# Attention scores one step earlier, and the split of the next chunk's input ahead of the last convolution

### What does this kernel compute?

```python
h = rms_norm(x, norm1_g[l])                        # 2048 x 1024
cols = h @ w_in[l]
a = spatial_gating(gelu(cols[..., :1024]), ...)    # gate_u, gate_v
p = sum(conv_w[k] * pp[:, k:k + L] for k in range(3)) + conv_b   # short convolution
x0, x1, v = jnp.split(p, 3, axis=-1)
u = x1 * v                                         # goes to the long convolution
s = einsum('bshd,bmhd->bhsm', q, k) / sqrt(128)    # 4 heads, 256 memory rows
pr = softmax(s); o = einsum('bhsm,bmhd->bshd', pr, v)
```

### What does the change do?

The score tasks S0 to S7 stand one step earlier: S0 comes right behind the last query block, S7 in step 10. TensorE's waits follow: S0 waits for two query heads instead of four, S4 for all, and T0 for the first four normalized tiles, since S4 has been counted by then. The split of h for the next chunk moves from the head of the chunk into the last step of the chunk before: on ScalarE the first piece goes ahead of the copy of the last projection and the other three follow it, on VectorE all four stand ahead of the last short convolution and gating. The first chunk's split stands before the loop, and the last chunk is followed by one that is not used.

```diff
@@ -140,7 +140,7 @@
 AUX3 = 12 * NCH + 64 + 16
 
 FFT_ORDER = [("filter", 0)] + [x for j in range(1, 8) for x in (("filter", j), ("inv", j - 1))] + [("inv", 7)]
-P1_TASKS = {4: "S0", 5: "S1", 6: "S2", 7: "S3", 8: "T0 S4", 9: "T1 S5", 10: "V0 T2 S6", 11: "T3 S7",
+P1_TASKS = {3: "S0", 4: "S1", 5: "S2", 6: "S3", 7: "S4", 8: "T0 S5", 9: "T1 S6", 10: "V0 T2 S7", 11: "T3",
             12: "V1 T4 U0", 13: "T5 U1", 14: "V2 T6 U2", 15: "T7 U3", 16: "V3", 17: "G0", 18: "G1", 19: "G2",
             20: "G3"}
 CONV_ROW = {"x0": 0, "x1": 4, "v": 8}
@@ -947,7 +947,9 @@
             for task, j in tasks(n):
                 if task == "S":
                     if j == 0:
-                        pe.wait_ge(s.pair_done, pairs.step(4))
+                        pe.wait_ge(s.pair_done, pairs.step(4) - 2)
+                    if j == 4:
+                        pe.wait_ge(s.pair_done, pairs.value())
                     pe.wait_ge(s.score_free, score.step() - 1)
                     rows = slice(j % 4 * P, (j % 4 + 1) * P)
                     for hh in range(2):
@@ -956,7 +958,7 @@
                     mm.then_inc(s.score_full, 1)
                 if task == "T":
                     if j in (0, 4):
-                        pe.wait_ge(s.p_ready, score.value())
+                        pe.wait_ge(s.p_ready, score.value(0 if j else -1))
                     pe.wait_ge(s.pt_ready, turned.step() - 1)
                     prob = [b.prob0, b.prob1][j // 4]
                     at = (j // 2 % 2) * MEM + j % 2 * P
@@ -1276,12 +1278,16 @@
     done.n = 8
     main.n = m_of[("pad", 0)]
     pairs.n = 6
+
+    def input_hi(j):
+        act.wait_ge(s.h_in[j], chunk.value(1, 16))
+        act.activation(b.h_hi[:, 2 * j:2 * j + 2, :], b.h_raw[:, j, :].rearrange("p (k c) -> p k c", k=2), ACT.Copy
+                       ).then_inc(s.h_hi_done, 1)
+
+    act.wait_ge(s.block_done, done.value())
+    for j in range(4):
+        input_hi(j)
     with repeat(act, NCH, [(his, 24), (done, 24), (main, 24), (chunk, 1), (pairs, 4), (conv, 12), (nb, 8), (turned, 8), (aux, 12)]):
-        act.wait_ge(s.block_done, done.value())
-        for j in range(4):
-            act.wait_ge(s.h_in[j], chunk.value(1, 16))
-            act.activation(b.h_hi[:, 2 * j:2 * j + 2, :], b.h_raw[:, j, :].rearrange("p (k c) -> p k c", k=2), ACT.Copy
-                           ).then_inc(s.h_hi_done, 1)
         for n, (name, j) in enumerate(P1_STEPS):
             count = 4 if name == "gate_v" else 1
             for _ in range(count):
@@ -1294,6 +1300,8 @@
                 act.activation(b.q_tmp[:, j % 2, :], m, ACT.Copy).then_inc(s.main_free, 1)
             elif name in CONV_ROW:
                 slot = conv.n % 4
+                if n == len(P1_STEPS) - 1:
+                    input_hi(0)
                 act.wait_ge(s.conv_done, conv.value(-min(3, conv.n)))
                 act.activation(b.p_buf[:, slot, 2:2 + CH], m, ACT.Copy).then_inc(s.main_free, 1)
                 conv.step()
@@ -1324,6 +1332,8 @@
             if name == "gate_v":
                 act.wait_ge(s.var_ready, chunk.step())
                 act.activation(b.small[:, 16:20], b.small[:, 12:16], ACT.Sqrt).then_inc(s.vsqrt_done, 1)
+        for j in range(1, 4):
+            input_hi(j)
         aux.step(12)
     act.drain().then_inc(s.phase_end, 1)
     act.wait_ge(s.phase_end, 8)
@@ -1625,15 +1635,20 @@
                 done(ins)
         ins.then_inc(s.p_ready, 1)
 
-    with repeat(dve, NCH, [(los, 24), (link, 84), (main, 24), (chunk, 1), (pieces, 4), (score, 8), (norm, 8), (turned, 8), (aux, 12), (conv, 12)]):
+    def input_lo():
         for j in range(4):
             dve.wait_ge(s.h_hi_done, pieces.step())
             dve.tensor_tensor(b.h_lo[:, 2 * j:2 * j + 2, :], b.h_raw[:, j, :].rearrange("p (k c) -> p k c", k=2),
                               b.h_hi[:, 2 * j:2 * j + 2, :].bitcast(F32), ALU.subtract).then_inc(s.h_split, 1)
+
+    input_lo()
+    with repeat(dve, NCH, [(los, 24), (link, 84), (main, 24), (chunk, 1), (pieces, 4), (score, 8), (norm, 8), (turned, 8), (aux, 12), (conv, 12)]):
         for n, (name, j) in enumerate(P1_STEPS):
             count = 4 if name == "gate_v" else 1
             for _ in range(count):
                 split_lo()
+            if n == len(P1_STEPS) - 1:
+                input_lo()
             before = [w for w in tasks(n - 1) if w[0] == "S"]
             for _, k in before:
                 normalize(k)
```

### Where does the old version spend its time?

How to read it: one execution, slowest core, us unless ns; L and a number is a source line. 1 busy time by engine, 2 the same in 40 slices (tenths; PEclk the granted TensorE clock), 3 DMA queues, 4 the chain that set the end, 5 groups by cost and what they waited for, 6 DMA issues and landing times.

```text
span 3673.4 us, 48564 instructions
## 1 busy us (share of the span) xinstructions
PE 3227.1 (88%) x16957; PEld 2604.5 (71%) x16958; DVE 1845.1 (50%) x2589; ACT 1357.9 (37%) x1942; POOL 283.3 (8%) x400
## 2 busy tenths in 40 slices
PE   4658888888678769999999999647999999999997
PEld 1347777777522368878878888416999999999996
DVE  6336565556402234343433434455666666666774
ACT  3343233323124222332322322413444454454654
POOL 1100100000000010010000100100000010010021
PEclk9779999999859769999999999867999999999998
DMA  3652323232267552252442532613666666667895
GB/s 120 237 206 80 134 79 131 77 131 78 103 219 194 177 213 96 92 199 94 139 154 92 178 115 92 245 62 127 202 213 213 199 210 210 205 200 235 299 303 178
DMA packets 162038, 599.42 MB, mean 163 GB/s; under 512 B 18990, under 2 KB 19566, under 8 KB 156574
## 3 DMA queue, kind: packets, MB, share of 16 engines
q1 hardware_dynamic: 114352, 406.26, 32.6%
q0 software_dynamic: 47568, 191.59, 16.1%
HBM read 495.01 MB, written 104.86 MB: 163 GB/s over the span
## 4 chain that ended last, share of the span: by engine, by line
PE 70%; DMA 11%; DVE 8%; issue 6%; ACT 3%; POOL 1%; POOLq 0%; SPq 0%; DVEq 0%; ACTq 0%
PE psum L843 21%; PE psum L845 21%; PE psum L844 20%; DMA fft_c<-in_fft_tables_dram 2%; DMA hT_scratch<-h_stage 2%; PE psum L1190 1%; DMA acc_scratch<-x_res 1%; PE psum L1170 1%; PE psum L1178 1%; DMA piece<-br_scratch 1%; PE psum L1184 1%; PE psum L1031 1%; ACT w_hi L1206 1%; DMA decay<-in_decay_dram 1%; DMA acc_scratch<-y_t,idx_late 1%
## 5 line engine op out<-in xcount | busy, mean ns | idle before, releaser
L1531 DVE TENSOR_TENSOR w_lo<-w_raw,w_hi 128x1024 fp32r<-128x1024 f32 x664 | 811.4, 1223 | 715.0 <-ACT w_hi L1206 706.9
L1206 ACT ACTIVATE w_hi<-w_raw 128x1024 fp32r<-128x1024 f32 x664 | 697.8, 1052 | 375.7 <-PE psum L845 348.3
L843 PE MATMUL psum<-h_lo,w_hi 128*128 128x512 f32 x1408 | 566.5, 402 | 65.7 <-DVE h_lo L1631 35.0
L843 PE MATMUL psum<-xin_lo,w_hi 128*128 128x256 f32 x2048 | 582.5, 284 | 9.6 <-DVE w_lo L1531 8.0
L845 PE MATMUL psum<-xin_hi,w_lo 128*128 128x256 f32 x2048 | 581.9, 284 | 0.0
L844 PE MATMUL psum<-xin_hi,w_hi 128*128 128x256 f32 x2048 | 579.3, 283 | 0.0
L844 PE MATMUL psum<-h_hi,w_hi 128*128 128x512 f32 x1408 | 562.0, 399 | 0.0
L845 PE MATMUL psum<-h_hi,w_lo 128*128 128x512 f32 x1408 | 561.3, 399 | 0.0
L843 PEld LDWEIGHTS psum<-xin_lo,w_hi 128*128 128x128 f32 x2048 | 389.1, 190 | 10.9 <-DVE w_lo L1531 8.2
L844 PEld LDWEIGHTS psum<-xin_hi,w_hi 128*128 128x128 f32 x2048 | 388.9, 190 | 0.6
L845 PEld LDWEIGHTS psum<-xin_hi,w_lo 128*128 128x128 f32 x2048 | 387.9, 189 | 0.0
(11 more groups left out here) (318 smaller groups left out, 4337.6 us busy)
## 6 DMA issues: line engine op xcount, KB each, us to landing
w_raw<-in_moe_blocks_dram SPq DMA_DIRECT2D x380, 512.0 KB, 4.2
w_raw<-in_p_blocks_dram SPq DMA_DIRECT2D x260, 512.0 KB, 3.5
piece<-br_scratch POOLq DMA_DIRECT2D x30, 512.0 KB, 6.5
hT_scratch<-h_stage POOLq DMA_DIRECT2D x5, 2048.0 KB, 13.7
h_raw<-hT_scratch POOLq DMA_DIRECT2D x20, 512.0 KB, 5.7
piece<-hT_scratch POOLq DMA_DIRECT2D x20, 512.0 KB, 9.0
x_in<-in_x_dram POOLq DMA_DIRECT2D x16, 512.0 KB, 5.4
decay<-in_decay_dram POOLq DMA_DIRECT2D x8, 1024.0 KB, 9.9
```

Source lines behind the costliest of these rows:

```text
L843: pe.matmul(o, a[0], c[1], start=first, stop=False)
L1206: act.activation(b.whi[slot], b.raw[slot], ACT.Copy).then_inc(s.hi_ready, 1)
L1531: dve.tensor_tensor(b.wlo[slot], b.raw[slot], b.whi[slot].bitcast(F32), ALU.subtract).then_inc(s.w_ready, 1)
```

### What were the times without the change?

| what | value |
|---|---|
| median of 3 runs | 3673.65 us (3673.49 to 3677.39) |
| the profiled execution | 3674.96 us, its span 3673.4 us |
| mean granted TensorE clock | 0.931 |
| TensorE busy over the span | 3227.1 us (88%) |
| VectorE, ScalarE busy | 1845.1 us (50%), 1357.9 us (37%) |
| the four chunks | about 265 to 985 us |
| TensorE's waits for `h_lo`, 447 to 628 us | 8.3 us, once |
| TensorE's waits for `prob` (normalized), 447 to 628 us | 8.0 us, twice, the longest 4.8 |
| TensorE's waits for `prob` (exponentials), 447 to 628 us | 2.1 us, twice |

### What did the forecast say?

The prediction took TensorE to set the pace of each chunk, with VectorE and ScalarE rounds pacing the score steps after the change. Seams 27.6 plus scores 16 minus last split 5.7 gave 38 us, so 3636 us; range 3624 to 3648.

### Faster or slower?

Faster: a run takes 1.2% less time than it did.

| | before | after |
|---|---|---|
| median | 3675.2 us (3673.49 to 3677.39, 4 runs) | 3631.89 us (3629.59 to 3636.05, 4 runs) |
| ratio | | 0.9883, 95% interval 0.9866 to 0.9900 |
| span of the profiled execution | 3673.4 us | 3631.3 us |
| TensorE busy | 3227.1 us | 3212.5 us |
| mean granted clock | 0.931 | 0.931 |

The kernel is 43 us faster, 1.2% and clear of the interval. 38.8 of the 42.1 us between the two spans are gained in the stage of the change: the small store behind the last chunk starts at 946.79 us instead of 985.59.

A forecast was written before the change was run, and what follows sets the result against it.

The forecast's parts named there:

- The first piece of h is ready 6.8 us sooner at each seam: Seam between chunks: first h_hi starts near 436.4, TensorE near 438.8 instead of 445.58, 6.8 us sooner.
- No fall of the clock behind the seam, worth 2.4 us each, so three seams are 3 x 9.2 us: Stretch behind each seam: clock stays up, worth 2.4 us; the seams enter the forecast sum with 27.6 us.
- The score waits change place, and 4.0 us a chunk remain, 16 us in all: Score steps: 8.0 us of probability waits per chunk give way to other waits; 4.0 us per chunk gained, 16 in all.
- The two parts add up: Whole change: seam gain of 27.6 us and score gain of 16 us were simply added.
- The unused split behind the last chunk costs 5.7 us: Behind the last chunk: an unneeded split delays VectorE about 5.7 us ahead of the small store, which lies on the chain.
- The sum of 38 us, 3636 us: Whole kernel: 27.6 + 16 - 5.7 = 38 us less, so 3636 us, range 3624 to 3648.

### Why the total was right, and which step was not

**Main cause.** The 43 us come from three things: TensorE no longer stops long at the three seams between chunks, it waits less in the score steps, and its clock stays up inside the last three chunks, which it does only when both of the others are done. In numbers of the two traces: 20.1 us from the seams, 11.0 us of shorter waits inside the four chunks, 11.9 us because the same matmuls of these chunks ran at a higher granted clock (TensorE busy 625.3 us instead of 637.2; in the second chunk the clock is 1.00 instead of 0.97), and 5.3 us paid behind the last chunk. The rest of the 42.1 us between the two spans, 1.2 us ahead of the first chunk and 3.3 us behind the stage, lies where nothing was changed.

- *The first piece of h is ready 6.8 us sooner at each seam.* Right: from the last gating task to the next product it took 2.65 us instead of 9.3, and TensorE idled 1.60 us as forecast.
- *No fall of the clock behind the seam, worth 2.4 us each, so three seams are 3 x 9.2 us.* The clock did stay at 1.00 there, but this is the step that failed as a gain of the seam. With the split moved alone, the time from a chunk's first product to its last gating task was 171.5 us (before, 170.3 to 172.1), and TensorE's busy time in the four chunks 638.7 us against 637.2: what the clock gave behind the seams was lost again in the score steps, where it fell to 0.67 and 0.55 in the 6 us behind idle times of 4.8 and 3.2 us. The Trainium skill, TensorE: Matmul & The Clock Gate, section "What's actually happening", says that the clock has two levels, 1.2 and 2.4 GHz, and follows how busy the array has been lately; the traces agree, with stretches at 0.50 behind the old seam and at 1.00 behind the new one, and show that the same work may pay the low clock in one place or another. With matmuls of no use put into those two waits, the clock stayed at 1.00 and the stretch around them took 4.4 us less, though this program had a new stop elsewhere and its total shows no clear gain (ratio 0.9941 to the kernel before, the same as without them).
- *The score waits change place, and 4.0 us a chunk remain, 16 us in all.* Right in mechanism; the 4.0 us are not worked out in the prediction. With the scores moved alone the chunks gained 2.0, 2.8, 3.9 and 3.1 us, 11.8 in all (3658.8 us, ratio 0.9953), nearly all of it (11.1) shorter waits. In the second chunk the 8.0 us of waits for normalized probabilities went and 5.3 us of others came: the pace is the round of VectorE and ScalarE. Leaving out one 0.7 us reduction of each round in the changed kernel took 22 us off it (3609.5 us).
- *The two parts add up.* They don't inside the chunks, and this is what the prediction overlooked. Between a chunk's first product and its last gating task the split alone loses 1.6 us, the scores alone gain 11.8, both gain 22.9, so 12.7 us are had only together, and they are clock: TensorE's busy time is 637.2 us before, 638.7 with the split alone, 636.6 with the scores alone and 625.3 with both. With the scores alone the clock was low behind each seam's 8.3 us stop (0.52 over 5 us at the head of the second chunk) and again behind an idle time of 2.64 us in the score steps (0.52 over 2 us in the last three chunks); with both, the same 2.64 us in these chunks left it at 1.00. Why the shorter idle time is followed by the low clock in one kernel and not in the other stays open.
- *The unused split behind the last chunk costs 5.7 us.* Measured 5.3: the small store came 12.5 us after the last gating task instead of 7.2.
- *The sum of 38 us, 3636 us.* Measured 3631.9, 43 us less. In the stage the two traces show 38.8 us, 1.2 of them because the first chunk began earlier. That the sum came so near is partly luck: inside the chunks it had 7.2 us of clock booked to the seams and 16 us to the scores, 23.2 in all, and 22.9 were measured, but the seams' share doesn't exist by itself and the scores' share is 11 us of waits and not 16.
- *How firm the 12.7 us are.* They come from one trace of each kernel, in which the later three chunks repeat each other within 0.2 us (before: within 1.1). The medians say less: the halves gain 18.8 and 15.9 us, the whole 43.3, which is 8.6 us more than both, and each gain has an interval of 6 to 7 us to either side. Behind the stage, where no variant changes anything, the traces of the four kernels differ by up to 7 us (2682.6 to 2690.0).
- *A seam is made by ScalarE's copies and VectorE's order.* The forecast moved both together and didn't part them. Moving ScalarE's four copies alone gave nothing (3674.3 us, ratio 0.9998): VectorE's convolution, gating and a 3.1 us gap stood between the last product and `h_lo` all the same, and TensorE idled 9.2 us. With all of the split moved, but VectorE making `h_lo` right behind the gating in the same pass of the loop, the gap was gone and TensorE's idle time 6.2 us. With `h_lo` ahead of convolution and gating it is 1.6 us. So the turn of VectorE's loop, taken off the path, is 3.0 us of the gain, convolution and gating are 4.65, and 0.9 goes back for the later convolution. The Trainium skill, Runtime: NRT & Kernel Launch, section "Instruction fetch mechanics", says that a taken branch to a page that isn't held stops an engine until it is fetched; the rows are in line with that, but no run here tells fetching from other work at the turn.

### What carries over to other kernels?

Idle times of the matmul engine should be summed with what the clock costs behind each of them: here, shortening one of two kinds of waits gave back only its own length, and shortening both gave the clock as well. So it can pay to try such changes together before dropping one that brings little alone. Work that the next pass of a loop begins with can stand in the last step of the pass before, ahead of what the critical engine doesn't wait for; moved on one of two engines in the path, it may do nothing, as with ScalarE's copies here. A last pass that prepares for a pass that never comes has a price where the chain leaves the loop, 5.3 us here.

### What did the runs show of the hardware?

- VectorE spent 3.0 to 3.4 us at the head of this loop waiting for nothing in the profile, at each of the three turns and in every kernel but one. The exception is the kernel in which four subtractions (4.6 us), for which everything was ready, stood between the gating and the turn: there the gap could not be seen.
- An idle time of the same length is not always followed by the same clock. TensorE's wait for transposed probabilities ahead of the second value product, 2.6 us at most in each chunk, ends in these windows of the changed kernel's first and second chunk (us, PE busy, granted clock, DMA share, GB/s), at 0.72 and at 1.00 (with the scores moved alone, the clock was low behind it in all four chunks):

```profile
356.00:362.00 6.00, 4.01 (x15) 0.72 0.26 91
...
523.00:529.00 6.00, 3.36 (x20) 1.00 0.34 98
```
- With twenty-eight more matmul instructions in its loop, TensorE stopped for 2.28, 2.15 and 1.90 us about 1 us into the second, third and fourth chunk, and not in the first. What caused it was not tried.
